# One transformer layer with 32 experts: the first expert's rows made by one-hot matmuls, and the last two experts added to gathered rows and written over the output

## What was changed

- Expert 0's rows are no longer gathered: 32 matmuls of the h2 blocks with a one-hot matrix give them turned. Slab 0 starts on the first half of them.
- The turning of the gates, the index lists of experts 0 and 1 and the eight bias products move from ahead of slab 0 into pass 0, between its slabs; `sums` is stored by block, behind slabs 13 to 16 in the queue.
- The last block of h2 is scaled on ScalarE, and VectorE chooses that block's experts earlier. 13 extra matmuls (`keep_warm`), whose result nobody reads, stand around the rank matmuls.
- `sums` is copied to the output after expert 29. Experts 30 and 31 are each added on chip to gathered rows, those of 30 from `sums` and those of 31 from the output, and written over the output.

```diff
@@ -44,7 +44,6 @@
 SLOT_OF = [0, 1, 6, 7, 10, 11, 8, 9, 2, 3, 4, 5]
 HIGHS, LOWS = 4, 3
 EARLY = 4
-BIAS_BANK = [0, 1, 2, 3, 4, 5, 0, 1]
 DIST = 896
...
@@ -397,17 +398,12 @@
                         sp.wait_ge(o_ready, 2)
                     if g == 6:
                         sp.wait_ge(op_done, 2 * NB)
-                        for b in range(NB):
-                            sp.wait_ge(h2_stored[b], 16)
-                    if g == 8:
-                        sp.wait_ge(row_in, 16)
-                        sp.wait_ge(second_in, 16)
-                    if g == RING:
-
-                        for b in range(NB):
-                            sp.wait_ge(bias_added, 2 * NB)
-                            sp.dma_start(sums[b * P:(b + 1) * P, :], X[:, b, :]).then_inc(sums_begun, 16)
-                        sp.dma_start(sums[T:T + CAP, :], X[0:CAP, 0, :]).then_inc(sums_begun, 16)
+                    b = g - RING - 2
+                    if 0 <= b < NB:
+                        sp.wait_ge(bias_added, 2 * b + 2)
+                        sp.dma_start(sums[b * P:(b + 1) * P, :], X[:, b, :]).then_inc(sums_begun[b], 16)
+                        if b == NB - 1:
+                            sp.dma_start(sums[T:T + CAP, :], X[0:CAP, b, :]).then_inc(sums_begun[b], 16)
                     if g >= RING:
                         sp.wait_ge(slab_used, g + 1 - RING)
                     load(g, *slab_source(p, s))
...
-            sp.wait_ge(y_stored, 16 * (NE - 1))
-            sp.dma_start(out_v[0:32], sums_v[0:32]).then_inc(out_done, 16)
-            further(sp, over_pass, last=over_out)
+            sp.wait_ge(y_stored, 16 * (NE - 2))
+            for half in range(2):
+                sp.dma_start(out_v[32 * half:32 * half + 32], sums_v[32 * half:32 * half + 32]).then_inc(out_done, 16)
+            further(sp, over_pass, over_sums, over_out)
             sp.wait_ge(out_done, 32)
-            sp.wait_ge(rows_out, 16)
+            sp.wait_ge(rows_out, 32)
...
+            def base_rows(n, to, source):
+
+                pool.sem_inc(fetches, 1)
+                nc.gpsimd.indirect_dma_start(to, None, source, bass.IndirectOffsetOnAxis(ap=list_row[0:CAP, n:n + 1], axis=0),
+                                             bounds_check=T - 1, oob_is_err=False).then_inc(base_in, 16)
+
+            def rows_over(n):
+
+                pool.wait_ge(y_ready, n + 1)
+                pool.sem_inc(fetches, 1)
+                nc.gpsimd.indirect_dma_start(out_rows, bass.IndirectOffsetOnAxis(ap=list_row[0:CAP, n:n + 1], axis=0),
+                                             yrows, None, bounds_check=T - 1, oob_is_err=False).then_inc(rows_out, 16)
+
             def last_rows():
 
-                row = bass.IndirectOffsetOnAxis(ap=list_row[0:CAP, NE - 1:NE], axis=0)
                 pool.wait_ge(hrT_done, NE)
-                pool.wait_ge(y_stored, 16 * (NE - 1))
-                pool.sem_inc(fetches, 1)
-                nc.gpsimd.indirect_dma_start(hrow, None, sums, row).then_inc(base_in, 16)
-                pool.wait_ge(y_ready, NE)
+                pool.wait_ge(y_stored, 16 * (NE - 2))
+                base_rows(NE - 2, hrow, sums)
                 pool.wait_ge(out_done, 32)
-                pool.sem_inc(fetches, 1)
-                nc.gpsimd.indirect_dma_start(out_rows, row, yrows, None, bounds_check=T - 1, oob_is_err=False).then_inc(rows_out, 16)
+                rows_over(NE - 2)
+                pool.wait_ge(actT_done, NE)
+                pool.wait_ge(rows_out, 16)
+                base_rows(NE - 1, glu, out_rows)
+                rows_over(NE - 1)
 
...
@@ -504,34 +513,33 @@
 
             for b in range(NB):
                 pool.wait_ge(h2_stored[b], 16)
-            pool.wait_ge(idx_ready, 1)
-            fetch(hrow, place_idx[0:CAP, 0:1], row_in)
+            pool.wait_ge(hrT_done, 1)
             pool.wait_ge(idx_ready, 2)
-            fetch(yrows, place_idx[0:CAP, 1:2], second_in)
+            fetch(hrow, place_idx[0:CAP, 1:2], row_in)
+            pool.wait_ge(entry_ready, 3)
+            for j in range(8):
+                enter(j)
             for p in range(NE + 2):
                 if p == 1:
                     for j in range(8, 16):
                         enter(j)
...
                 if p >= 2:
                     n = p - 2
-                    if n == NE - 1:
+                    if n == NE - 2:
                         last_rows()
                         break
                     put(n, place_row[0:CAP, n:n + 1] if n < EARLY else list_row[0:CAP, n:n + 1])
                 n = p + 2
...
@@ -736,6 +744,10 @@
                 act.wait_ge(sq_x, NB + b + 1)
                 act.wait_ge(ms_x, NB + b + 1)
                 nc.scalar.activation(msx[:, NB + b:NB + b + 1], msx[:, NB + b:NB + b + 1], ACT.Sqrt).then_inc(sd_x, 1)
+                if b == NB - 1:
+                    act.wait_ge(h2_scaled, 1)
+                    act.wait_ge(rs_x, 2 * NB)
+                    nc.scalar.activation(h2[:, b, :], h2[:, b, :], ACT.Copy, scale=rsx[:, NB + b:NB + b + 1]).then_inc(h2_ready, 1)
                 act.wait_ge(h2_ready, b + 1)
                 act.dma_start(h2_v[b], h2[:, b, :]).then_inc(h2_stored[b], 16)
                 if b == 0:
@@ -754,7 +766,11 @@
             def u_out(n):
 
                 act.wait_ge(up_done, n + 1)
-                act.wait_ge(actrow_ready, n) if n else act.wait_ge(sums_begun, 16 * (NB + 1))
+                if n:
+                    act.wait_ge(actrow_ready, n)
+                else:
+                    act.wait_ge(sums_begun[0], 16)
+                    act.wait_ge(sums_begun[1], 16)
...
             act.wait_ge(lg_done, NB)
             w_high(2, 2)
-            for b in range(NB):
-                act.wait_ge(h2_stored[b], 16)
-            act.wait_ge(gT_done, 1)
-            nc.scalar.activation(gates_st[0:3 * NE, :], ps[0:3 * NE, 2, :], ACT.Copy).then_inc(gT_ready, 1)
-            act.wait_ge(b1_in, 32)
-            for half, raw in enumerate((b1_sb, b1_two[:, :])):
-                nc.scalar.activation(b1_st[:, half, :], raw, ACT.Copy).then_inc(b1hi_ready, 1)
-            act.wait_ge(eye_ready, 1)
-            nc.scalar.activation(sel[:, :], ident[:, 0:CAP], ACT.Identity, scale=0.0, bias=eye[:, 0, 0:1]).then_inc(sel_ready, 1)
-            rows_high(0, 0)
+            act.wait_ge(first_rows, 1)
+            nc.scalar.activation(ht_hi[:, 0, 0:4 * CAP], ps[:, 6, CAP:5 * CAP], ACT.Copy).then_inc(first_hi, 1)
+            w_high(3, 3)
+            act.wait_ge(hrT_done, 1)
+            nc.scalar.activation(ht_hi[:, 0, 4 * CAP:8 * CAP], ps[:, 7, CAP:5 * CAP], ACT.Copy).then_inc(hthi_ready, 1)
+
+            def bias_parts():
+
+                for b in range(NB):
+                    act.wait_ge(h2_stored[b], 16)
+                act.wait_ge(gT_done, 1)
+                nc.scalar.activation(gates_st[0:3 * NE, :], ps[0:3 * NE, 4, :], ACT.Copy).then_inc(gT_ready, 1)
+                act.wait_ge(b1_in, 32)
+                for half, raw in enumerate((b1_sb, b1_two[:, :])):
+                    nc.scalar.activation(b1_st[:, half, :], raw, ACT.Copy).then_inc(b1hi_ready, 1)
+                act.wait_ge(eye_ready, 1)
+                nc.scalar.activation(sel[:, :], ident[:, 0:CAP], ACT.Identity, scale=0.0, bias=eye[:, 0, 0:1]).then_inc(sel_ready, 1)
 
             for p in range(NE + 1):
...
-                    if g >= 3:
+                    if g == 4:
+                        bias_parts()
+                    if g >= 4:
                         w_high(g, s)
...
-                    if 2 <= p < NE and s == 3 or p == NE and s == 2:
+                    if 2 <= p < NE and s == 3:
                         act.wait_ge(slab_used, last_down(p - 2))
                         y_out(p - 2)
                     if p == 1 and s == 8 or 2 <= p < NE and s == 6:
                         act_high(p - 1, act_hi[:, :])
-            act.wait_ge(y_stored, 16 * (NE - 1))
-            act.dma_start(out_v[32:64], sums_v[32:64]).then_inc(out_done, 16)
 
...
@@ -1144,10 +1169,17 @@
                     v.wait_ge(op_done, w + 1)
                     cell = X[:, b, s * W:(s + 1) * W]
                     TT(cell, bank(w if w < 4 else w % 2), cell, ALU.add).then_inc(res_ready, 1)
-                if b == 3:
-                    choose(2)
-                norm_x(b, NB + b)
-                h2_out(b)
+                if b < NB - 1:
+                    norm_x(b, NB + b)
+                    h2_out(b)
+            k = 2 * NB - 1
+            v.wait_ge(res_ready, 2 * NB)
+            TT(h2[:, NB - 1, :], X[:, NB - 1, :], n2row[:, :], ALU.mult).then_inc(h2_scaled, 1)
+            v.wait_ge(sq_x, k + 1)
+            TS(msx[:, k:k + 1], ssx[:, k:k + 1], 1.0 / D, EPS, ALU.mult, ALU.add).then_inc(ms_x, 1)
+            choose(2)
+            v.wait_ge(sd_x, k + 1)
+            nc.vector.reciprocal(rsx[:, k:k + 1], msx[:, k:k + 1]).then_inc(rs_x, 1)
             choose(3)
...
-            v.wait_ge(h2_stored[2], 16)
             hot(0)
...
```

(202 more changed lines are left out.)

7 lines of the change are left out of this document (4 added, 3 removed).

## What the kernel has to compute

```python
def reference(x, ...):
    ...
    x = x + (mixed @ w_out[l]).astype(x.dtype)
    h2 = rms_norm(x, norm2_w[l])
    x = x + moe_ffn(h2, w_router[l], b_router[l], w1[l], b1[l], w2[l], b2[l])

def moe_ffn(h, w_router, b_router, w1, b1, w2, b2):
    ht = h.reshape(T, D)                                    # T = 512, D = 1024
    logits = (ht @ w_router + b_router).astype(jnp.float32)
    top_val, top_idx = lax.top_k(logits, TOP_K)             # TOP_K = 4 of 32
    gates = jax.nn.softmax(top_val, axis=-1)
    ...
    def expert_block(args):
        xb, e = args
        u = xb @ w1[e] + b1[e]                              # w1[e]: 1024 x 2048
        glu = jnp.minimum(u[:, :D_FF], SWIGLU_LIMIT)
        lin = jnp.clip(u[:, D_FF:], -SWIGLU_LIMIT, SWIGLU_LIMIT)
        act = glu * jax.nn.sigmoid(SWIGLU_ALPHA * glu) * (lin + 1.0)
        return act @ w2[e] + b2[e]                          # w2[e]: 1024 x 1024
    y_blocks = lax.map(expert_block, (x_blocks, block_e))
    y = y_blocks.reshape(P, D).astype(jnp.float32) * gate_buf[:, None]
    out = jax.ops.segment_sum(y, tok_buf, num_segments=T + 1)[:T]
```

## Where the time went without the edit

| | before |
|---|---|
| time, median of 3 (range), us | 1485.48 (1485.3 to 1485.59) |
| the profiled execution's own time, us | 1485.52 |
| its span in the profile, us | 1483.8 |
| mean granted TensorE clock | 0.989 |
| busy, TensorE / VectorE / ScalarE / GpSimd | 98% / 82% / 70% / 19% |
| one low part of a slab on VectorE (L1127), mean, x384 | 2.29 us |
| one high part of a slab on ScalarE (L717), mean, x384 | 1.92 us |
| stretch 310 to 345 us: TensorE busy, clock, DMA share | 27.1 of 35.0 us, 0.71, 0.49 |
| stretch 345 to 370 us: the same | 23.0 of 25.0 us, 0.93, 1.00 |
| stretch 500 to 1400 us: the same | 900.0 of 900.0 us, 1.00, 1.02 |

### One profiled run, no edit

One profiled execution on the slowest core, in us unless ns is written; L12 is line 12 of the kernel. 1 busy time (PEld: TensorE's weight loads), 2 busy tenths in 40 slices (PEclk: granted clock), 3 DMA queues, 4 the chain that ended last, 5 costly groups with the idle time before them and its releaser, 6 DMA issues. The chain is left out here.

```text
span 1483.8 us, 17112 instructions
## 1 busy us (share of the span) xinstructions
PE 1448.0 (98%) x6730; PEld 1019.3 (69%) x6731; DVE 1219.7 (82%) x996; ACT 1042.1 (70%) x837; POOL 275.3 (19%) x98
## 2 busy tenths in 40 slices
PE   7999999989999999999999999999999999999996
PEld 6777776556667666667666666666667766666764
DVE  5868856368999988888888888888888888888884
ACT  5555542226887787787878888878877877877873
POOL 0000000006522211212222122221222221222211
PEclk9999999988999999999999999999999999999998
DMA  5221024229999999999999999999999999999982
GB/s 212 86 86 57 29 103 153 103 98 372 399 392 381 386 380 372 383 381 385 381 385 373 378 380 378 384 380 386 379 381 387 380 382 374 375 386 381 377 310 85
DMA packets 93523, 459.22 MB, mean 309 GB/s; under 512 B 10060, under 2 KB 10188, under 8 KB 60640
## 3 DMA queue, kind: packets, MB, share of 16 engines
q1 hardware_dynamic: 82496, 427.19, 73.9%
q0 software_dynamic: 7840, 25.55, 7.6%
q10 hardware_dynamic: 3104, 5.36, 1.0%
HBM read 440.91 MB, written 19.43 MB: 310 GB/s over the span
## 5 line engine op out<-in xcount | busy, mean ns | idle before, releaser
L1127 DVE TENSOR_TENSOR w_lo<-ring,w_hi 128x2048 fp32r<-128x2048 f32 x384 | 869.9, 2286 | 123.6 <-PE ps L1656 84.4
L717 ACT ACTIVATE w_hi<-ring 128x2048 fp32r<-128x2048 f32 x384 | 734.3, 1921 | 187.1 <-PE ps L1656 158.6
L1649 PE MATMUL ps<-w_hi,ht_hi 128*96 128x512 f32 x1024 | 283.5, 399 | 3.0 <-issue 3.0
L1653 PE MATMUL ps<-w_hi,ht_lo 128*96 128x512 f32 x1024 | 279.3, 394 | 0.0
L1656 PE MATMUL ps<-w_lo,ht_hi 128*96 128x512 f32 x1024 | 278.4, 393 | 0.0
L472 POOL DMA_INDIRECT sums<-HT,list_row x27 | 154.9, 5738 | 450.8 <-ACT HT L785 418.6
L1653 PEld LDWEIGHTS ps<-w_hi,ht_lo 128*96 128x96 f32 x1024 | 166.2, 162 | 71.9
L1656 PEld LDWEIGHTS ps<-w_lo,ht_hi 128*96 128x96 f32 x1024 | 165.7, 162 | 71.5
L1649 PEld LDWEIGHTS ps<-w_hi,ht_hi 128*96 128x96 f32 x1024 | 161.1, 163 | 66.0 <-issue 3.5
L1665 PE MATMUL ps<-w_hi,act_hi 128*96 128x512 f32 x496 | 137.4, 399 | 0.0
L1670 PE MATMUL ps<-w_lo,act_hi 128*96 128x512 f32 x496 | 135.0, 394 | 0.0
(11 more groups left out here) (263 smaller groups left out, 1275.3 us busy)
## 6 DMA issues: line engine op xcount, KB each, us to landing
ring<-in_w SPq DMA_DIRECT2D x384, 1024.0 KB, 8.0
ring<-in_w_in SPq DMA_DIRECT2D x13, 1024.0 KB, 5.1
ring<-in_w_out SPq DMA_DIRECT2D x2, 2048.0 KB, 11.9
X<-in_x SPq DMA_DIRECT2D x4, 512.0 KB, 6.7
h_rows<-HT ACTq DMA_DIRECT2D x4, 512.0 KB, 2.7
sums<-X SPq DMA_DIRECT2D x4, 512.0 KB, 14.6
ring<-in_w_in SPq DMA_DIRECT2D x4, 256.0 KB, 5.9
n2row<-in_n2r ACTq DMA_DIRECT2D x1, 512.0 KB, 6.1
```

The costliest lines, as they stand in the source:

```text
L717: nc.scalar.activation(w_hi[g % HIGHS][:, :], slot_of(g), ACT.Copy).then_inc(whi_ready, 1)
L1127: TT(w_lo[g % LOWS][:, :], slot_of(g), w_hi[g % HIGHS][:, :].bitcast(f32), ALU.subtract).then_inc(wlo_ready, 1)
L1649: MM(ps[0:CAP, c, :], a_hi, hi[:, c * W:(c + 1) * W], start=k == 0, stop=False)
L1653: MM(ps[0:CAP, c, :], a_lo, hi[:, c * W:(c + 1) * W], start=False, stop=False)
```

## Timing with the edit

New time over old: 0.9962, so close to no change.

| | before | new kernel |
|---|---|---|
| time, median (range), us | 1485.12 (1484.15 to 1485.59) | 1479.34 (1478.97 to 1481.17) |
| the profiled execution's own time, us | 1485.52 | 1480.58 |
| its span, us | 1483.8 | 1478.9 |
| mean granted TensorE clock | 0.989 | 0.996 |

Ratio 0.9962, 95% interval 0.9952 to 0.9971: the kernel is 5.7 us faster, between 4.3 and 7.1. The forecast was 9.5. The profiled execution lies 1.2 us above the median.

What follows compares the result with a forecast made beforehand. TensorE was taken to be busy without a gap from 370 us to the last slab, so only the loop's two ends could give time: 6.5 + 3 = 9.5 us, 1485.5 to 1476.0, range 1471.5 to 1480.0.

Steps and rivals of the forecast that it cites:

- The end: After the last slabs: output copy done early, so the last sum starts near 1470 instead of 1476.5, 6.5 us less.
- The start: Before and in pass 0: slab 0 6.5 us sooner, clock worth 2, some given back; pass 0 ends 3 us earlier.
- VectorE's 1.5 us: In pass 0: eight bias adds beside the low parts make VectorE pace slabs 3 to 7, perhaps 1.5 us lost.
- The 2 us gap: Behind pass 0: the 2 us gap and the slow clock there were to remain.
- The other side: Per-block sums stores queue behind weights, pass 1 starts 10 us late, gains eaten: 1486 us; same 0.04, slower 0.03.

Runs made afterwards that it cites:

- the new start alone: New kernel with the old end put back (copy to the output and last rows as before), against the kernel before: 1482.29 us, ratio 0.9977.
- the new end alone: Kernel before with only the copy after expert 29 and experts 30 and 31 added to gathered rows and written over: 1482.77 us, ratio 0.9980.

## Afterwards

### Why the prediction was right on the start and wrong on the end

**The main cause.** The change makes the kernel 5.7 us faster (1485.12 to 1479.34 us, ratio 0.9962, 0.9952 to 0.9971), and it does so by both ends of the expert loop: with the new start alone the kernel took 1482.29 us, 3.4 less than before, and with the new end alone 1482.77 us, 3.0 less (the kernel before, timed beside these, took 1485.65). The forecast was 1476.0 us, 9.5 less than before; the result lies near the upper end of its range of 1471.5 to 1480.0. The missing part is at the end: the write of expert 30's rows over the output, an indirect DMA issued by GpSimd, held that engine for 6.50 us because VectorE formed the low parts of the last three weight slabs (6.68 us without a pause) beside it. (A low part is a slab minus its rounded high part, both in SBUF.) With those low parts cut to 8 columns the same write took 0.96 us and the kernel 1473.88 us, ratio 0.9926, some 11 us below the kernel before.

**The end, 6.5 us forecast, 3.0 measured: the step that failed.** The prediction let expert 30's rows land 5 to 6 us after its sum, taking the pace of the last write of the kernel before, which runs when every other engine is done. In the new kernel 11.0 us passed between the end of the sum (1455.40) and the start of the gather that waits for the rows (1466.44); with VectorE free, the three low parts cut to 8 columns, it was 5.4 us (1455.08 to 1460.51), what the prediction had assumed. So the last sum started 6.36 us after the last matmul, not about 1 us. The rest of the step held: the copy to the output was issued at 1435.3 and 1435.9 and landed 7.7 us later in the median, long before the gather, the gather took 3.8 to 5.0 us over the runs against 5 forecast, and what follows the last sum stayed at 6.0 us.

That the low parts on VectorE and not the chain's length do it was shown without leaving any work out: with expert 30's sum moved behind the three low parts, 5.8 us later, the write took 0.96 us on GpSimd and the kernel 1480.01 us, the new kernel's time within its interval. Of the early sum's head start of 5.8 us only 0.6 reached the gather. The Trainium skill, page "SBUF — State Buffer", section "Who interferes with whom", states that a VectorE instruction with two SBUF inputs contends with a GpSimd instruction that reads SBUF, over a port pair that the two share and that is locked for one of them at a time. The trace agrees with that: the low part subtracts one SBUF operand from another, the write takes its row indices from SBUF, and it ended at 1462.85, 0.85 us after the last low part ended at 1462.00. The same section also reports a probe in which `tensor_tensor`, the operation that forms the low parts, did not stall a DMA; here the measurement decides, 6.50 us beside it against 0.96 us without. That it is these ports, and not another thing that the two share, no run here separates.

The rows of the kernel before had given warning, though not the price. There the add of each expert's rows to the sums, an indirect DMA too, took GpSimd 5.74 us on average beside the low parts, and the last write 0.94 us with VectorE done. The last add took only 2.82 us, although low parts ran beside it from its start to its end:

```profile
1456.96 6.69 DVE L1127 TENSOR_TENSOR w_lo<-ring,w_hi 128x2048 fp32r<-128x2048 f32 x3
...
1459.91 2.82 POOL L472 DMA_INDIRECT sums<-HT,list_row  x1 [27.43 <-ACT HT L785]
...
1478.73 0.94 POOL L485 DMA_INDIRECT out<-HT,list_row  x1 [10.29 <-DVE HT L1340]
```

So the price beside low parts is not one figure, and what sets it stays open. The prediction took the pace of the write that ran alone.

**The start, 3 us forecast, 3.4 measured: near, in part by luck.** Pass 0 ended 5.2 us earlier and not 3, but pass 1 gave 1.3 back, so 3.9 us reached the last matmul, and the new start alone made the kernel 3.4 us faster. It came out near 3 because misses offset: slab 0 was 1.1 us earlier than forecast and VectorE's 1.5 us were not spent, while the 1.3 us of pass 1 were not in the sum. Slab 0 started 7.6 us earlier (328.79 against 336.38), where 6.5 was forecast. Of the work moved between the slabs 2.4 us came back, with the clock's gain on slab 0 in it. The forecast that VectorE, with eight bias adds to fit in, would pace slabs 3 to 7 at a cost of 1.5 us did not come true: from 328 to 357 us TensorE waited 0.35 us in all. The 2 us gap ahead of pass 1 remained, as forecast (2.02 us against 2.03).

**The 1.3 us that pass 1 gave back: not foreseen.** It is a load of a function table on ScalarE, 1.28 us, that used to run while the engine waited for VectorE's clamp. The diff put a second wait, for a store of the sums, ahead of the gate, and then the load itself waited for the clamp. With that wait moved to an earlier instruction the load ran ahead of the clamp again, TensorE's 1.16 us of idle time in pass 1 was gone, and pass 1 took 28.50 us instead of 29.79. The kernel's time, 1478.51 us, ratio 0.9957 (0.9942 to 0.9972), is not told from the new kernel's. The 1.28 us agrees with the figure of about 1283 ns that the Trainium skill, page "ScalarE: Activation LUTs", section "What ACT_TABLE_LOAD costs", gives for the load.

**The extra matmuls: part of the start's gain.** Without the 13 matmuls whose result nobody reads the granted clock was 0.59 over most of the one-hot matmuls, between the levels of 1.2 and 2.4 GHz, after TensorE had stood idle for 2.00 and 1.33 us around the rank matmuls. They took 9.90 us instead of 7.36, and the kernel took 1482.62 us in the median, 3.3 more (2.2 by the ratios). Its times fell in two groups, 1480.3 to 1480.5 and 1482.6 to 1484.9, and only the upper one was profiled, so what the extra matmuls are worth in the whole kernel is known only roughly. They do not hold the clock in every execution either: with one wait moved and all 13 in place, a profiled execution of 1481.50 us had a granted clock of 0.53 from 318 to 321 us, while they ran, and the times were again in two groups, 1477.0 to 1478.5 and 1481.05 to 1481.50. What picks the group stays open.

**The other side.** The stores of the sums by block were feared to release expert 0's output late. They landed in 6.9 us in the median instead of 14.6, and ScalarE took up expert 0's first products 0.04 us after the last matmul of pass 0 (357.21 to 357.25). Only the place of the wait for the third of them cost time, the 1.3 us above.

### What to carry to other kernels

In this kernel an indirect DMA issued by GpSimd took 0.96 us on that engine alone and 2.82 to 6.50 us beside back-to-back subtractions of two SBUF operands on VectorE. Where one comes to lie on the path to the end, price it from a row that has the same neighbours, and look at what VectorE does in that stretch before moving work earlier. When a wait is added ahead of an activation that changes the function table, look in the trace whether the table load still runs ahead of the last wait: here it no longer did, that cost 1.3 us in pass 1, and moving the added wait to an earlier instruction gave it back. Profile an execution of each group where the times fall in two.

### What the hardware showed that was not expected

- Making the input of a GpSimd scatter ready 5.8 us earlier brought the gather behind it 0.6 us forward (1467.05 to 1466.44), since the scatter stretched from 0.96 to 6.50 us.
- The last indirect add in the kernel before took 2.82 us on GpSimd beside low parts from its start to its end, where the adds ahead of it took 5.5 to 5.9 us.
- 64 records of 128x96 fp32 matmuls at full clock took 7.36 us, and 9.90 us where the clock was 0.59 over most of them; the slab behind them was at full clock either way.
- Eight extra 128x512 matmuls took 2.10 us in one execution and 3.32 us in another, where the granted clock fell to 0.53 while they ran.
